# A decoder trunk without its filler products on TensorE

### Which function is being tuned?

```python
h = _rmsnorm(x, norm_pre_mix[l]) * (1.0 + sc1) + sh1
mix, s_new, v_rows = _mixer(h, s0, lb[l], ...)
x = x + g1 * _rmsnorm(mix, norm_post_mix[l])
h = _rmsnorm(x, norm_pre_ffn[l]) * (1.0 + sc2) + sh2
if l % 2 == 0:
    f = _swiglu(h, w_ffn_gate[j], w_ffn_up[j], w_ffn_down[j])
else:
    f = _moe(h, w_router[j], b_router[j], w_exp_gate[j], w_exp_up[j], w_exp_down[j])
x = x + g2 * _rmsnorm(f, norm_post_ffn[l])
```

### Which lines change?

The helper `warm` and its ten calls are taken out: one after the first norm, two in the norms at the end of each mixer and one more after the first layer's, three in the norms after the dense channel mixer, and three in the routing. Nothing takes their place: TensorE goes to its next wait.

```diff
-            def warm(n, bank):
-
-                for _ in range(n):
-                    M.matmul(PS[:, bank, 0:T], ONES[:, :], CF[:, 0:T], start=True, stop=True)
...
             turn(0, ROWS0[:, 0, :], 7)
-            warm(3, 0)
             pe.wait_ge(sem("tail_set"), 2)
...
                 pause(2 * l, (3,))
-                warm(3, 0)
                 stats(range(0, 2))
-                warm(2, 0)
                 stats(range(2, 4))
                 pause(2 * l, range(4, KD))
                 stats(range(4, KD))
                 spread_rstd(3)
-                if l == 0:
-                    warm(3, 0)
...
                     pause(1, (3,))
-                    warm(3, 0)
                     stats(range(0, 2))
-                    warm(2, 0)
                     stats(range(2, 4))
                     pause(1, range(4, KD))
                     stats(range(4, KD))
                     spread_rstd(3)
-                    warm(3, 0)
...
             pause_turn(2)
-            warm(3, 2)
             pe.wait_ge(aux_out, x[0])
...
             pe.wait_ge(sem("hm1_out"), TT)
-            warm(2, 3)
             pe.wait_ge(ada_made, len(ADA_GROUPS))
...
             ins.then_inc(sem("routing_in"), 1)
-            warm(1, 3)
             pe.wait_ge(sem("rows_out0"), 2)
```

### Where does the old version spend its time?

The page is one execution under the profiler, slowest core; times in us unless marked ns, Lnnn a source line. Parts: engine busy times, 40 slices in busy tenths (PEclk is TensorE's granted clock), DMA queues, the critical chain, the costliest instruction groups (busy, mean ns, idle before and its releaser), DMA issues.

```text
span 1883.2 us, 29363 instructions
## 1 busy us (share of the span) xinstructions
PE 1821.7 (97%) x11888; PEld 1415.9 (75%) x11888; DVE 965.4 (51%) x1307; ACT 756.3 (40%) x927; POOL 171.3 (9%) x203
## 2 busy tenths in 40 slices
PE   7999999999999999999999999999999999999997
PEld 5977999997999988879999974356556655555553
DVE  5477555556444445586645642355455544433333
ACT  4534434544434335334344442244444444333322
POOL 1400015400000004000055010000000000000000
PEclk9999999999999999999999999999999999999999
DMA  9745455682665645534467639999999999999986
GB/s 354 223 142 163 126 188 168 209 283 90 203 211 180 238 132 179 169 101 123 163 200 214 234 128 407 398 397 392 405 402 397 392 409 389 331 328 361 380 314 242
DMA packets 257485, 488.04 MB, mean 259 GB/s; under 512 B 16951, under 2 KB 145081, under 8 KB 257346
## 3 DMA queue, kind: packets, MB, share of 16 engines
q1 hardware_dynamic: 247936, 458.02, 68.7%
q0 software_dynamic: 9392, 28.05, 4.7%
q10 hardware_dynamic: 18, 0.04, 0.0%
HBM read 473.45 MB, written 12.59 MB: 258 GB/s over the span
## 4 chain that ended last, share of the span: by engine, by line
PE 77%; DMA 9%; DVE 8%; ACT 3%; issue 2%; SPq 0%; POOL 0%; DVEq 0%; ACTq 0%; POOLq 0%
PE ps L2770 13%; PE ps L2771 12%; PE ps L2842 11%; PE ps L3600 6%; DMA mraw<-in_w_exp_down 5%; DMA mraw<-in_w_exp_up 3%; PE ps L3609 3%; PE ps L3493 2%; PE ps L3752 2%; PE ps L2741 2%; PE ps L3645 2%; PE ps L3646 2%; PE ps L3651 2%; DVE mhi L1531 1%; PE ps L3521 1%
## 5 line engine op out<-in xcount | busy, mean ns | idle before, releaser
L886 DVE TENSOR_TENSOR wlo<-raw,whi 128x1024 fp32r<-128x1024 f32 x244 | 297.4, 1239 | 305.4 <-ACT whi L1957 304.4
L2770 PE MATMUL ps<-h1h,whi 128*128 128x320 f32 x1248 | 382.9, 319 | 6.5 <-DVE h1l L993 3.9
L2771 PE MATMUL ps<-h1l,whi 128*128 128x320 f32 x1248 | 370.1, 309 | 0.0
L1957 ACT ACTIVATE whi<-raw 128x1024 fp32r<-128x1024 f32 x244 | 249.9, 1047 | 168.4 <-DMA raw<-in_w_in 48.8
L2770 PEld LDWEIGHTS ps<-h1h,whi 128*128 128x128 f32 x1248 | 234.6, 188 | 18.4 <-issue 11.7
L2771 PEld LDWEIGHTS ps<-h1l,whi 128*128 128x128 f32 x1248 | 235.1, 188 | 0.0
L1531 DVE TENSOR_TENSOR mhi<-mraw,mhi 128x2048 fp32r<-128x2048 f32 (+1 forms) x70 | 151.9, 2170 | 146.3 <-ACT mhi L2290 141.2
L2842 PE MATMUL ps<-h1h,wlo 128*128 128x320 f32 x1200 | 201.3, 310 | 0.0
L2842 PEld LDWEIGHTS ps<-h1h,wlo 128*128 128x128 f32 x1200 | 181.6, 188 | 0.8 <-issue 0.8
L2290 ACT ACTIVATE mhi<-mraw 128x2048 fp32r<-128x2048 f32 (+1 forms) x70 | 127.1, 1816 | 133.6 <-DMA mraw<-in_w_exp_up 85.6
L1762 DVE TENSOR_TENSOR mhi<-mraw,mhi 128x2048 fp32r<-128x2048 f32 (+1 forms) x35 | 75.9, 2169 | 127.2 <-PE ps L3651 112.9
(11 more groups left out here) (566 smaller groups left out, 3070.9 us busy)
## 6 DMA issues: line engine op xcount, KB each, us to landing
mraw<-in_w_exp_down SPq DMA_DIRECT2D x176, 512.0 KB, 10.5
raw<-in_w_in SPq DMA_DIRECT2D x128, 512.0 KB, 3.8
mraw<-in_w_exp_gate SPq DMA_DIRECT2D x123, 512.0 KB, 8.9
mraw<-in_w_exp_up SPq DMA_DIRECT2D x123, 512.0 KB, 10.6
raw<-in_w_ada SPq DMA_DIRECT2D x56, 512.0 KB, 3.8
mraw<-in_w_exp_gate SPq DMA_DIRECT2D x59, 384.0 KB, 6.7
mraw<-in_w_exp_up SPq DMA_DIRECT2D x59, 384.0 KB, 8.9
pause<-in_w_ada SPq DMA_DIRECT2D x32, 512.0 KB, 7.1
```

Of the source, the lines that this page charges most:

```text
L886: V.tensor_tensor(WLO[:, u % RAW_UNITS, 0:w], RAW[:, u % RAW_UNITS, 0:w], WHI[:, h % HI_UNITS, 0:w].bitcast(F32), ALU.subtract).then_inc(l ...
L1957: A.activation(WHI[:, h % HI_UNITS, 0:w], RAW[:, u % RAW_UNITS, 0:w], ACT.Copy).then_inc(hi_made, 1)
L2770: M.matmul(out_, w, v[0], start=start, stop=False, skip_group_check=True)
L2771: M.matmul(out_, w, v[1], start=False, stop=False, skip_group_check=True)
```

### How fast was the old version?

| | |
|---|---|
| median of 3 runs | 1887.21 us (1884.81 to 1890.86) |
| profiled execution | 1885.34 us |
| its span | 1883.2 us |
| mean granted TensorE clock | 0.998 |
| TensorE matmul busy | 1821.7 us, 97% of the span |
| VectorE busy | 965.4 us, 51% |
| ScalarE busy | 756.3 us, 40% |
| records of the fillers (L2732) | 60, median 433 ns each, from 23.6 to 1139.8 us |
| chain that ended last | TensorE 77%, DMA 9%, VectorE 8%, ScalarE 3%, issue 2% |

### What did the forecast say?

It took TensorE at block ends to wait for the norm's operands from VectorE, leaving the clock as the cost: three block ends at 2 us each, less a direct gain under 1 us, plus 5 us: 1892 us, range 1885 to 1899.

### What happened to the run time?

The kernel needs nearly the same time, 0.47% more.

| | before | after |
|---|---|---|
| median | 1887.21 us (1884.81 to 1890.86, 5 runs) | 1895.0 us (1894.45 to 1900.11, 5 runs) |
| profiled execution, its span | 1885.34 us, 1883.2 us | 1900.11 us, 1898.3 us |
| mean granted clock of the profiled execution | 0.998 | 0.985 |
| mean granted clock of the other four executions | | 0.989 to 0.990 |

The ratio is 1.0047 with a 95% interval of 1.0031 to 1.0063: slower by half a percent (the two medians alone give 1.0041).

The account below looks back on a forecast made before the run.

Parts of the forecast that it names:

- the opposite, that nothing falls: Whole kernel: the spread's matmuls and the statistics keep the clock up, time 1886.5 us; chance 0.46 within 0.3%.
- Taking them out frees nothing.: Block end: fillers lie inside TensorE's wait for VectorE, so removal frees nothing there; whole direct gain under 1 us.
- The clock falls without the fillers.: Block ends of both layers and the dense mixer: TensorE mostly stands, so its clock falls to the lower level.
- A slow stretch runs at half speed.: Behind a clock fall: a factor of two over some 5 us or more, read from transposes, 246 against 123 ns.
- The fall comes behind the second spread: Block ends of both layers and the dense mixer: about 2.5 us lost, less where VectorE paces, so 2 us each.
- The sums of squares were left out of the sum: Norm statistics: not in the forecast time; the loss could reach 12 us if they also run slow.
- No loss in the routing.: Routing: no loss counted from taking its fillers out.
- No loss after the start: After the program's start: no loss counted from taking fillers out.
- a term that was too large: Block ends, behind the second spread: 2 us lost at each of three.
- two that were left out: Sums of squares and routing: neither had a loss in the forecast time.

### Why was the prediction right in its direction and wrong in its places?

The prediction was 1892 us, slower, because the clock would fall at the three block ends; the opposite, that nothing falls, it held nearly as likely (0.46 against 0.49). Measured were 1895.0 us against 1887.21 us, 7.8 us more (by the ratio 0.47%, 0.31 to 0.63), in its range. The main cause: without wide fillers TensorE's clock falls to half behind the thinned-out stretches, and work that others wait for runs at half speed there. The largest piece is 32 records of modulation rows between the sums of squares of each block end, 3.64 us instead of 1.91 us.

- *"Taking them out frees nothing."* Right. TensorE's first product of the dense mixer follows VectorE's operand in both kernels; without fillers the wait before it only grew from 1.10 to 2.76 us.
- *The clock falls without the fillers.* Right, and it is the main cause of the loss. The mean granted clock went from 0.998 to 0.989 in typical executions, and in the trace it reads 0.50 in and behind the norms and in the routing. With all fillers kept but cut from 320 to 8 columns, the clock was 0.985 to 0.987 and the kernel was 0.62% slower (0.46 to 0.77): fillers that no longer hold the clock are worth nothing. The Trainium skill, page "TensorE: Matmul & The Clock Gate", section "Part 1: The HAM clock gate (the "warmup" mystery)", says that the throttled state is the default and that activity releases it; this trace agrees on the release, with 0.50 from 443 to 449.8 us, where TensorE was busy for 5.49 of 6.80 us, and 0.99 in the stretch behind it.
- *A slow stretch runs at half speed.* Right: the modulation rows took 3.64 us instead of 1.91 us at a clock of 0.50. The forecast had read the factor from transposes of two shapes, 128*128 at the start (246 ns) and 128*64 later (123 ns); transposes of the first shape took 2.78 us for 24 at the program's end, 116 ns each, so the factor stands.
- *The fall comes behind the second spread, where the reciprocal root of the second norm goes out to the partitions, and costs about 2 us at each of three block ends.* This step failed, by place and by size. The clock does fall there, but with those fillers alone left out (and those after the first norm) the kernel was 2.6 us slower, and the two block starts in that trace lost 0.2 and 0.6 us. The third block end has no such filler: behind it the routing's begin. VectorE, which makes the operands, is busy for 3.33 of 3.40 and 6.70 of 6.80 us of low clock at these two starts and sets the pace, so a slower TensorE is mostly hidden. An estimate from the mean clocks says how much is hidden in all: 0.989 to 0.990 over 1893 us is some 40 us at the lower level, 0.998 before some 7 us; the extra 33 us would cost some 16 us if all of it held up the chain, and 7.8 us were measured.
- *The sums of squares were left out of the sum* and only named as a way to a larger loss. This step failed: they were the largest part. With the fillers around them alone left out the kernel was 6.5 us slower (1892.46 against 1885.99 us). Between the sums TensorE computes 32 records of modulation rows; these took 3.64 us instead of 1.91 us, and the sums behind them, the reciprocal root and the next block all wait for that.
- *"No loss in the routing."* This step failed. With the routing's fillers alone left out the kernel took 1890.43 us against 1885.99 us, 4.4 us more, of which its trace puts 2.6 us in the routing. Two groups of products on the path ran at the half clock, 1.92 us instead of 1.06 and 4.59 us instead of 2.96. The delay of 3.83 us at the end of the routing was still 3.83 us 50 us later and 4.43 us at the output: the experts did not give it back, although their weight stream kept the DMA engines busy (share 1.02 to 1.03 in the stretches of the routing).
- *"No loss after the start"* nearly held. The first product behind the first norm started within 0.02 us of before; then the clock fell there too (0.51 from 26.6 to 30.1 us), and 0.2 us remained. A further 1.6 us came from the spell of low clock at 163 us; whether that belongs to these fillers is not shown.

That the time came out near was luck in part: a term that was too large stood beside two that were left out. In the profiled execution the three block ends lost 2.7, 1.6 and 1.4 us, 5.6 us together and near the 6 us forecast, but 4.5 us of it in the sums and only 1.1 us behind the second spread; the routing's 2.8 us came on top.

### What carries over to other kernels?

A filler that lies wholly in a wait cost nothing here and can still be worth its place: before taking it out, look at what TensorE runs in the microseconds behind the wait, since that is what runs at the lower clock. The fall costs where TensorE itself is on the path there (row products, gathers, transposes that others wait for) and hardly where another engine paces it. A filler has to be judged by the granted clock of the stretch behind it, not by being there: ten calls with 8 columns did what none did.

### What did the runs show of the hardware that was not expected?

- The clock falls late and hits the next work: in the trace without fillers it was still 1.00 from 440 to 443 us, with TensorE busy 1.27 of 3.00 us, and 0.50 from 443 to 449.8 us, with TensorE busy 5.49 of 6.80 us.
- It fell although TensorE was never wholly idle for long: the longest waits in that norm were 2.42 and 2.76 us, with short products between them.
- At the half clock the 32 modulation records of 256 columns nearly doubled, from 1.91 to 3.64 us. The records of the sums, of 80 columns, slowed less evenly: the first 16 went from 0.61 to 0.76 us behind ScalarE's squares, the next 16 from 0.48 to 0.86 us, and the last 32, over whose course the clock rose again, from 0.76 to 1.10 us.
- The clock column reads 1.00 in the first microseconds while the transposes there take 246 ns each, against 116 ns for ones of the same shape at the end; here the column says nothing about the start of the program.
- How long that slow start lasts differs from one execution to the next, whatever the change: 16 modulation records at 15 us took 1.05 us before and 1.90 us in the kernel without the routing's fillers, which was 1.0 us late by 21 us. With the narrow fillers the first eight transposes already took 136 ns each (1.09 us), and that kernel was 1.25 us early at the same product. A comparison of two traces carries this difference along to the end.
